# A two-block network with expert layers: where layer two's expert weights land, in which order they are loaded, and three smaller moves

## The chip, the cores and the metric

One core of a Trainium2 chip runs the kernel. The metric is the device time of one launch in microseconds (us); each time shown is a median of several launches. Everything computes in fp32. TensorE (PE in the rows) multiplies, VectorE (DVE) and ScalarE (ACT) work on what lies in SBUF and PSUM, GpSimd (POOL) issues the gathers, SyncE (SP) issues nearly all weight loads.

## The reference, cut to what matters

```python
for l in range(2):                      # first block, D = 1024
    h, hc = modulate(rmsnorm(x)), modulate(rmsnorm(xc))    # x: 512 tokens, xc: 256 context tokens
    p = h @ w_in[l]                     # pc = hc @ (w_in[l][:, :512] if l == 1 else w_in[l])
    q, k = rope(rmsnorm(heads(p)))      # "qa", "qb": 8 heads each; "ka", "kb" also over the context
    x = x + gt1 * merge(global_attention, window_attention, short_conv) @ w_out[l]
    h2 = modulate(rmsnorm(x))
    aff = softmax(h2 @ w_router); gate, idx = top_k(aff, 64)        # each of 16 experts takes 64 tokens
    xs = h2[idx]
    y = (silu(xs @ w_g[e]) * (xs @ w_u[e])) @ w_d[e]                # three 1024 x 1024 weights per expert
    x = x.at[idx].add(gt2 * y * gate)
    # layer 0 does the same for xc (32 tokens per expert); layer 1 has no context output
x = second_block(x)                     # one more attention block: w_in_2, two attentions, w_out_2
```

## The kernel before, in words

Every engine has its own instruction stream; semaphores (`Count`, `event`) join them. The residual `xT` is kept with features on partitions (`xT[:, d, token]`, d = 0 to 7; tokens 0 to 511 are x, 512 to 767 the context). `plan_layer` and `plan_second` write the order of jobs of an attention block by hand, and all engines walk the same list.

**Head of a layer.** A job `("qk", l, name)` makes one 128-row projection, `hs` sums its squares per head, `rot` multiplies by the rotation matrix, and VectorE finishes the rotation with three operations. `pipelined` (L334) interleaves them: behind each job at most one waiting rotation, then the head sum of the job before. The two value products (`v`, L958) come last, and after them the attention begins with score products `S`, which need two free PSUM banks that VectorE clears.

**From layer 0's experts to layer 1.** ScalarE squares the updated `xT`, VectorE adds the squares (`add_part`, L2227), TensorE sums them over partitions with a matmul of ones (L1240), ScalarE takes the root over 512 and over 256 columns (L1525), VectorE the reciprocal (L1905) and the eight products per part (L1900), and ScalarE applies gain and shift (`norm`, L1519). Layer 1's first jobs are `ka` and `kb`, both over 768 tokens.

**Layer 1's experts.** The 16 experts run in four rounds of four. A round is 48 chunks (`r` counts them over all rounds, 0 to 191): gate, up and down weights for two pairs of experts, eight slices of 128 rows each. A chunk is 1 MB, for two experts, and TensorE uses it in eight matmul passes (L1328). Between chunks there are pieces: transposes of gathered tokens (`in`, L1263), of hidden values (`ht`, L1253), and scatter products that add a round's output to `xT` (`out`, L1269). The gathered tokens of round 0 need the tokens chosen by the router (`choose`, L2130) and the token rows that SyncE wrote to DRAM (`write_rows`, L1385); GpSimd issues the gathers (L1423).

**Where chunks land.** SyncE walks one list of chunks in order (L1402), waits for each one's place to be free (`load`, L1361), and issues it. There are six ring places and ten more (`more_ring`, L200). Five of the ten are used once (chunks 6 to 10), and the other eleven places take the rest in turn. Chunks 0 to 5 go into the ring, and so wait until the gate, branch and output weights there have been used. All others wait behind them, and the row writes stand behind chunk 13.

Of the kernel before, what the change touches and what calls it, by code (L numbers as in the profile page):

```python
# [36 lines left out]
MORE = 10  # L37
# [68 lines left out]
def program(nc, x, c, ctx_in, c_ctx, w_ada, b_ada, g_mix, g_ffn, w_in, qg_a, kg_a, qg_b, kg_b, sink_b, conv_w,  # L106
            w_branch, w_out, w_router, w_e_gate, w_e_up, w_e_down, norm_gain_2, w_in_2, q_norm_a_2, k_norm_a_2,
            sinks_a_2, q_norm_b_2, k_norm_b_2, w_out_2, consts, out):
    with ExitStack() as stack:
# [28 lines left out]
        sq = sb("sq", [P, NT])  # L138
        rs = sb("rs", [P, NT])
# [14 lines left out]

        ident = con[:, C_ID:C_ID + P]
# [43 lines left out]
        once = [obuf[:, 0:2 * D], qbuf[:, D:3 * D], hT[:, 4 * D:6 * D], hT[:, 2 * D:4 * D], xT[:, :, NX:NT]]  # L199
        more_ring = once + [obuf[:, 4 * D:6 * D], vbuf[:, 0:2 * D], merged[:, 4 * D:6 * D], merged[:, 2 * D:4 * D], flat[:, 0:2 * D]]  # L200
# [133 lines left out]
        def pipelined(jobs):  # L334
# [42 lines left out]
        def plan_layer(l):  # L377
            first = [("qk", l, "ka"), ("qk", l, "kb")] + [("qk", l, f"{w}{j}") for w in ("qa", "qb") for j in range(4)]
            first += [("v", l, 0), ("v", l, 1)]
            conv = [("conv_b", l, m) for m in range(4)]  # L380
            gates = {br: [(w, l, br, d) for d in range(KD) for w in ("gate", "branch")] for br in range(3)}
            dense = conv + gates[2] + gates[0] + gates[1] + [("rb", l), ("wout", l, 0), ("rr", l)]
            for d in range(1, KD):
                dense += [("wout", l, d), ("lg", l, d - 1)]
            dense.append(("lg", l, KD - 1))
            return pipelined(first) + attention_order(l) + with_modulation(l, dense)
# [3 lines left out]
        def plan_second():  # L390
            first = list(RAW) + [("v", 2, 0)] + [("qk", 2, f"qa{j}") for j in range(2, 4)]
            first += [("qk", 2, f"kb{j}") for j in range(4)] + [("qk", 2, f"qb{j}") for j in range(4)]
            first += [("v", 2, 1), ("v", 2, 2)] + [("silg", 2, d) for d in range(4)]
            return pipelined(first) + attention_order(2) + [("wt", 2, m, t) for m in range(4) for t in range(NX // P)]
# [16 lines left out]
        part_added = event("part_squares_added", [0, NX])  # L411
        xw_ready = event("mixed_in", [j for j in of("wout") if j[1] < DEPTH])
# [182 lines left out]
        def add_chunk(key, dmas):  # L595
            n = len(chunks)
            r = n - LOOPC[1] if 1 in LOOPC else 0
            s = n % RING
            if key[0:2] == ("expert", 1):
                s = n % RING if r < RING else r if r < RING + MORE else in_turn.pop(0)  # L600
                if not RING <= s < RING + len(once):
                    in_turn.append(s)
# [34 lines left out]

        def expert_dst(l, s, e):
# [3 lines left out]
            if s == RING + len(once) - 1:  # L642
                return once[-1][:, 4 * e:4 * e + 4, :]
            place = ring[:, s, :] if s < RING else more_ring[s - RING]
            return place.rearrange("p (e f) -> p e f", e=2)

        def second_weights(s, e, h):

            if s == RING + len(once) - 1:
                return once[-1][:, 4 * e + 2 * h:4 * e + 2 * h + 2, :]  # L650
            return expert_dst(1, s, 0)[:, e, h * 512:(h + 1) * 512]

        def expert_loads(l, i, r):
# [7 lines left out]
            if i == 0 and r == RING + len(once) - 1:  # L661
                return [(e, bass.AP(EXPERT_W[w].tensor, at + e * D * FH, [[FH, P], [NC, 4], [1, NC]])) for e in range(2)]
            return [(0, bass.AP(EXPERT_W[w].tensor, at, [[FH, P], [D * FH, 2], [1, FH]]))]
# [64 lines left out]
        for n, jobs in enumerate((FIRST + PLAN[0], PLAN[1], PLAN[2])):  # L728
            for j in jobs:
                for key in chunk_keys(j):  # L730
                    if key not in chunk_key:
                        add_chunk(key, chunk_dmas(key))
            if n < DEPTH:
                LOOPC[n] = len(chunks)
                for i in range(ROUNDS):
                    for r in range(RLEN):
                        add_chunk(("expert", n, i, r), [((n, e), src) for e, src in expert_loads(n, QUAD * i, r)])
# [93 lines left out]
        def _(pe):  # L831
# [68 lines left out]
            def run(j):  # L900
                kind, l = j[0], j[1]
                if kind == "side":
# [12 lines left out]
                    if k == KD - 1:  # L915
                        part(mm, key)
                        chunk_end[cn] = (full[SIDE], job[key][2])
                elif kind == "xt":
# [243 lines left out]
            def experts_first():  # L1162
# [81 lines left out]
            def experts_second():  # L1244
# [61 lines left out]
                for step in PAIR_STEPS:  # L1306
# [15 lines left out]
                    for h in range(2):  # L1322
                        for e in range(2):
                            s0 = pair * P + e * CX
                            to = ps[e * CX:(e + 1) * CX, b + h * 512:b + (h + 1) * 512]
                            if slot == RING + len(once) - 1:
# [33 lines left out]
        def _(sp):  # L1360
            def load(n):  # L1361
# [4 lines left out]
                elif slot == RING + 4:  # L1366
                    sp.wait_ge(hpre.sem, hpre.at[1, "mix", KD - 1, NX])
                elif slot == RING + 7:
                    sp.wait_ge(xw_ready.sem, xw_ready.at["wout", 1, KD - 1])
                elif slot == RING + 8:  # L1370
                    sp.wait_ge(rows_written, 16 * len(tok_ready.at))
                elif slot == RING + 9:
# [29 lines left out]
            for n in range(end, len(chunks)):  # L1402
                if n == LOOPC[1] + RING + 8:
                    write_rows(1)
                load(n)
# [84 lines left out]
        def _(act):  # L1490
# [28 lines left out]
            def norm(ph, w):  # L1519
                l = ph[0]  # L1520
                if l > 0:
                    for a, e in halves(w):
                        key = ("norm",) + ph + (a,)
                        b = A.read(key)
                        A.do(func(rs[:, a:e], ps[:, b:b + e - a], ACT.Sqrt, bias=epsn[:, 1:2]), rms_ready, key)  # L1525
                        A.release(key)
# [3 lines left out]
                for a, e in halves(w):  # L1530
# [17 lines left out]
            def run(j):  # L1548
# [5 lines left out]
                elif kind == "ns":  # L1554
                    root(rs, ("norm", 0, "mix"), NT, D)
                elif kind == "rsum":
# [108 lines left out]
            def experts_first():  # L1665
# [23 lines left out]
                def squares(h):  # L1689

                    last = ROUNDS - 1
                    for a, e in halves(NT):
# [13 lines left out]
                for i in range(ROUNDS):  # L1706
# [12 lines left out]
                    else:  # L1719
# [3 lines left out]
                        squares(0)  # L1723
                    output(i, 1)
                A.do(func(tmpc[:, 0:1], epsn[:, 1:2], ACT.Sqrt))
                squares(1)
# [59 lines left out]
            for l in range(DEPTH):  # L1786
                norm((l, "mix"), NT)
# [11 lines left out]
        def _(dve):  # L1799
# [102 lines left out]
            def norm(ph, w):  # L1902
                for a, e in halves(w):
                    V.need(rms_ready, ("norm",) + ph + (a,))
                    V.do(v.reciprocal(rs[:, a:e], rs[:, a:e]))  # L1905
                    scaled(ph, a, e, 0, KD)

            def run(j):
                kind, l = j[0], j[1]
                w = width(l, j[2] if kind in ("qk", "hs") else "")  # L1910
                if kind == "ns":
                    V.need(rms_ready, ("norm", 0, "mix"))
                    V.do(v.reciprocal(rs[:, 0:NX], rs[:, 0:NX]))
                elif kind == "acc":
# [265 lines left out]
            def experts_first():  # L2180
# [66 lines left out]
                for n in range(2, 4):  # L2247
                    added(("outc", last, n))
# [48 lines left out]
            for l in range(DEPTH):  # L2297
                if l > 0:
                    norm((l, "mix"), NT)
# [30 lines left out]
```

## Time and profile before

| | |
|---|---|
| median of three runs | 3202.59 us (3202.32 to 3209.05) |
| the profiled execution | 3202.06 us, its span 3200.2 us |
| TensorE busy | 3028.8 us (95% of the span) |
| VectorE, ScalarE, GpSimd busy | 1084.5, 606.6, 33.7 us |
| DMA | 567.83 MB, mean 177 GB/s |
| chain that ended last | PE 85%, DMA 10%, DVE 3% |

The profiled execution is one launch; its span runs from the first to the last instruction, and 1.9 us lie around it. Stages, from the span's start: layer 0's attention to about 960 us, its router and experts to 1665, layer 1's attention to 2329, its router and experts to 2850, and the second block to the end. All times in rows are us from the span's start.

### The profile page before, as it was taken

How to read it: one execution, taken by the hardware profiler on the slowest of the kernel's cores; microseconds unless marked ns; L12 is line 12 of the kernel's file. 1: busy time of each engine (PE TensorE's matmuls, PEld its weight loads, DVE VectorE, ACT ScalarE, POOL GpSimd, SP SyncE). 2: the span in 40 equal slices, each digit the busy share in tenths (PEclk: the TensorE clock that was granted, in tenths of full speed). 3: DMA queues.
4: the chain of work that ended last, by engine and by line, in shares of the span. 5: the costliest groups of instructions: out<-in, count | busy, mean ns of one | idle time of the engine just before them, and what ended most of it. 6: DMA issues, size and time to landing. Idle time of an engine off the chain costs nothing.

```text
span 3200.2 us, 32738 instructions
## 1 busy us (share of the span) xinstructions
PE 3028.8 (95%) x13109; PEld 1418.7 (44%) x13109; DVE 1084.5 (34%) x1612; ACT 606.6 (19%) x1100; POOL 33.7 (1%) x51
## 2 busy tenths in 40 slices
PE   7999999999995999999989999999969988999999
PEld 4565555555552222222224655444422222234547
DVE  4754544555534101010136554011130100127442
ACT  3135520000002110101022354000021001021161
POOL 1000000000000000000000000000000000000000
PEclk9999999999997999999999999999979999999999
DMA  7020014344423998988880200222279999972200
GB/s 244 0 80 14 14 60 143 120 150 133 153 98 111 378 332 316 336 314 316 314 238 0 79 21 32 77 73 75 91 293 409 409 409 409 409 272 67 78 1 27
DMA packets 306125, 567.83 MB, mean 177 GB/s; under 512 B 63432, under 2 KB 141528, under 8 KB 305848
## 3 DMA queue, kind: packets, MB, share of 16 engines
q1 hardware_dynamic: 301760, 554.10, 48.8%
q0 software_dynamic: 3904, 11.59, 1.0%
q8 instruction: 106, 1.74, 0.2%
q14 instruction: 43, 0.35, 0.0%
q10 hardware_dynamic: 312, 0.05, 0.0%
HBM read 558.35 MB, written 7.34 MB: 177 GB/s over the span
## 4 chain that ended last, share of the span: by engine, by line
PE 85%; DMA 10%; DVE 3%; issue 1%; SPq 1%; ACT 1%; POOL 0%; DVEq 0%; ACTq 0%; POOLq 0%
PE ps L897 35%; PE ps L1224 11%; PE ps L1231 5%; PE ps L1328 5%; PE ps L913 5%; PE ps L1079 3%; PE ps L1091 3%; PE ps L1125 3%; DMA ring<-in_w_e_down 2%; PE ps L966 2%; PE ps L1183 2%; PE ps L933 2%; PE ps L1269 2%; DMA ring<-in_w_e_up 2%; DMA ring<-in_w_e_gate 1%; DMA obuf<-in_w_e_down 1%
## 5 line engine op out<-in xcount | busy, mean ns | idle before, releaser
L897 PE MATMUL ps<-hT,ring 128*128 128x512 f32 (+1 forms) x2080 | 774.5, 530 | 5.5 <-ACT hT L1495 5.5
L897 PEld LDWEIGHTS ps<-hT,ring 128*128 128x128 f32 x2080 | 396.1, 191 | 371.0 <-issue 350.8
L1224 PE MATMUL ps<-ring,hT 128*64 128x512 f32 x1536 | 367.2, 605 | 2.3 <-ACT hT L1495 1.7
L1328 PE MATMUL ps<-ring,hT 128*64 128x512 f32 x816 | 195.1, 610 | 25.0 <-DMA ring<-in_w_e_down 15.8
L1224 PEld LDWEIGHTS ps<-ring,hT 128*64 128x64 f32 x1536 | 95.9, 136 | 226.7 <-issue 218.8
L1231 PE MATMUL ps<-ring,hT 128*32 128x512 f32 x1536 | 184.7, 598 | 0.0
L913 PE MATMUL ps<-hT,ring 128*128 128x512 f32 (+1 forms) x448 | 181.7, 534 | 0.7 <-DVEq L1480 0.7
L1495 ACT ACTIVATE prob<-ps 128x512 f32<-128x512 f32 (+1 forms) x67 | 46.5, 693 | 677.6 <-PE ps L897 677.6
L1495 ACT ACTIVATE prob<-prob,nms 128x768 f32<-128x768 f32 (+5 forms) x224 | 159.1, 710 | 25.1 <-DVE nms L2057 15.0
L897 PE MATMUL ps<-merged,ring 128*128 128x512 f32 (+1 forms) x416 | 155.7, 530 | 2.5 <-issue 2.2
L1091 PE MATMUL ps<-con,prob 128*128 128x128 f32 x872 | 140.7, 283 | 7.5 <-DVE merged L2081 6.5
L897 PE MATMUL ps<-obuf,ring 128*128 128x512 f32 (+1 forms) x384 | 143.2, 522 | 0.0
L1091 PEld LDWEIGHTS ps<-con,prob 128*128 128x128 f32 x872 | 96.8, 141 | 96.4 <-issue 80.4
L1495 ACT ACTIVATE hT<-ps,mod,amp 128x256 f32<-128x256 f32 x96 | 50.8, 529 | 382.7 <-PE ps L1263 195.8
L2188 DVE SCALAR_TENSOR_TENSOR xT<-ps,mod,xT 128x512 f32<-128x512 f32 x32 | 24.0, 751 | 285.7 <-PE ps L1183 285.7
L1328 PEld LDWEIGHTS ps<-ring,hT 128*64 128x64 f32 x816 | 53.4, 138 | 147.7 <-issue 96.7
L2259 DVE SCALAR_TENSOR_TENSOR xT<-ps,mod,xT 128x512 f32<-128x512 f32 x40 | 30.0, 751 | 260.1 <-PE ps L1269 259.6
L897 PEld LDWEIGHTS ps<-merged,ring 128*128 128x128 f32 x416 | 77.7, 190 | 78.3 <-issue 75.4
L1079 PE MATMUL ps<-kbuf,obuf 64*128 64x256 f32 (+2 forms) x576 | 103.2, 473 | 5.7 <-DVEq L1480 5.4
L1632 ACT COPY merged<-ps 128x512 f32<-128x512 f32 (+1 forms) x128 | 71.6, 559 | 176.3 <-PE ps L1091 134.0
L1984 DVE TENSOR_TENSOR prob<-prob,ps 128x768 f32<-128x768 f32 (+1 forms) x32 | 26.3, 822 | 227.5 <-PE ps L897 227.4
L897 PEld LDWEIGHTS ps<-obuf,ring 128*128 128x128 f32 x384 | 72.6, 190 | 65.1 <-issue 62.0
(283 smaller groups left out, 2903.2 us busy)
## 6 DMA issues: line engine op xcount, KB each, us to landing
ring<-in_w_e_gate SPq DMA_DIRECT2D x128, 512.0 KB, 6.6
ring<-in_w_e_up SPq DMA_DIRECT2D x128, 512.0 KB, 6.3
ring<-in_w_e_down SPq DMA_DIRECT2D x128, 512.0 KB, 6.6
ring<-in_w_in SPq DMA_DIRECT2D x49, 1024.0 KB, 5.5
ring<-in_w_ada SPq DMA_DIRECT2D x48, 1024.0 KB, 6.9
ring<-in_w_e_gate SPq DMA_DIRECT2D x38, 1024.0 KB, 18.4
ring<-in_w_e_up SPq DMA_DIRECT2D x32, 1024.0 KB, 18.5
ring<-in_w_e_down SPq DMA_DIRECT2D x32, 1024.0 KB, 18.8
```

The costliest lines, as they stand in the source:

```text
L897: mm = pe.matmul(ps[:, b + a:b + e], lhs[:, k, :], rhs[:, k, a:e], start=k == 0, stop=k == nk - 1)
L913: mm = pe.matmul(ps[:, BANK[SIDE]:BANK[SIDE] + hi - lo], ring3(slot)[:, k, m % 2 * P:(m % 2 + 1) * P], h3[:, k, lo:hi], start=k == 0, stop ...
L933: mm = pe.matmul(ps[:, b:b + CH], o2[:, k, t * P:(t + 1) * P], ring3(slot)[:, k, :], start=k == 0, stop=k == KD - 1)
L966: mm = pe.matmul(ps[:, b + t * n:b + (t + 1) * n], h3[:, k, t * P:(t + 1) * P], ring3(slot)[:, k, m * P:m * P + n], start=k == 0, stop=k = ...
L1079: mm = pe.matmul(ps[:, b[a] + c0:b[a] + c0 + w], q[r, u["g"], u["q0"]:u["q0"] + P], k[r, u["kj"], k0:k0 + w], start=True, stop=True)
L1091: mm = pe.transpose(ps[:, o:o + P], scored(j[1], j[2], a, u)[:, m * P:(m + 1) * P], ident)
L1125: mm = pe.matmul(out_, v(tiles[m], col), exp_, start=m == 0, stop=m == len(tiles) - 1, tile_position=(0, a * HD))
L1224: mm = pe.matmul(ps[e * CX:(e + 1) * CX, b + sub * 512:b + (sub + 1) * 512], lhs[:, k, s0:s0 + CX], expert_dst(0, slots[sub], e)[:, k % 2, :],
L1231: mm = pe.matmul(ps[e * CC:(e + 1) * CC, b + 1024:b + 1536], lhs[:, k, s0:s0 + CC], expert_dst(0, slots[e // 2], e % 2)[:, k % 2, :], star ...
L1328: mm = pe.matmul(to, lhs[:, k, s0:s0 + CX], second_weights(slot, e, h), start=k == 0, stop=k == KD - 1, tile_position=(0, e * CX))
L1495: return sc.activation(o, i, f, **kw)
L1632: A.do(sc.copy(*turned_to(j)), tb_done[r], j)
```

## The change

Four edits. (1) **Places and order of layer 1's expert chunks.** There are now twelve extra places in three classes. Four early ones are free before the output projection: two pieces of `obuf`, `vbuf`, and the context columns of `xT`. Four late ones are free in or after the router: two pieces of `merged` and two made of `pr` with `sq` and `rs`. Four are used once. Chunks 0 to 3 go to the early places, 4 to 9 to the ring, 10 to 13 to the late places, and then these fourteen places take chunks in turn. Chunks 19, 23, 27 and 38 go to the four places used once, and SyncE issues them right behind chunk 3. The row writes stand behind chunk 10. The place in `xT` takes each of its chunks in two DMAs of 1 KB lines, which happened once before and now happens every fourteenth chunk; the last late place takes two DMAs of 4 KB lines.

(2) **Norm of layer 1, x tokens.** TensorE sums the squares per token (four tokens' blocks, two columns each), ScalarE and VectorE take root and reciprocal of four numbers per partition, VectorE builds four diagonal blocks, a matmul of ones spreads them over all partitions, and VectorE multiplies `xT` by that PSUM bank.

(3) **Norm of layer 1, context tokens, and job order.** A job `nc` behind layer 1's first job does the context's sum, root, reciprocal and products. The first jobs are now `qa0`, `nc`, `qa1`, `ka`, `kb`.

(4) **Rotations.** In layers 0 and 1 a value product lets all waiting rotations go behind it, so the last but one query's rotation runs after the first value product, no longer after the second.

```diff
-        once = [obuf[:, 0:2 * D], qbuf[:, D:3 * D], hT[:, 4 * D:6 * D], hT[:, 2 * D:4 * D], xT[:, :, NX:NT]]
-        more_ring = once + [obuf[:, 4 * D:6 * D], vbuf[:, 0:2 * D], merged[:, 4 * D:6 * D], merged[:, 2 * D:4 * D], flat[:, 0:2 * D]]
+        early_places = [obuf[:, 4 * D:6 * D], obuf[:, 2 * D:4 * D], vbuf[:, 0:2 * D], [xT[:, 0:4, NX:NT], xT[:, 4:8, NX:NT]]]
+        late_places = [merged[:, 4 * D:6 * D], merged[:, 2 * D:4 * D], flat[:, 0:2 * D], [flat[:, 2 * D:3 * D], sqrs[:, 0:D]]]
+        once_places = [hT[:, 2 * D:4 * D], qbuf[:, D:3 * D], hT[:, 4 * D:6 * D], obuf[:, 0:2 * D]]
+        ONCE_AT = (19, 23, 27, 38)
...
-                if len(rots) > 1:
+                while len(rots) > (0 if j[0] == "v" and l < 2 else 1):
...
+            if l == 1:
+                first = first[2:4] + first[0:2] + first[4:]
...
+                first.insert(1, ("nc", l))
...
+        def second_place(r):
+            if r in ONCE_AT:
+                return RING + EARLY + LATE + ONCE_AT.index(r)
+            if r == 0:
+                n = len(chunks)
+                in_turn.extend(range(RING, RING + EARLY))
+                in_turn.extend((n + k) % RING for k in range(RING))
+                in_turn.extend(range(RING + EARLY, RING + EARLY + LATE))
+            in_turn.append(in_turn.pop(0))
+            return in_turn[-1]
...
-                for a, wd in ((0, NX), (NX, NC)):
-                    pe.wait_ge(part_added.sem, part_added.at[a])
-                    b = begin(("norm", 1, "mix", a))
-                    part(pe.matmul(ps[:, b:b + wd], ones[:, :], h3[:, 0, a:a + wd], start=True, stop=True), ("norm", 1, "mix", a))
+                b = begin(("nsum", 1))
+                for t in range(4):
+                    mm = pe.matmul(ps[:, b + 2 * t:b + 2 * t + 2], h3[:, 0, t * P:(t + 1) * P], ones[:, 0:2], start=True, stop=True)
+                need(factor_ready, 1)
+                part(pe.matmul(ps[:, b:b + NX], ones[:, :], sq[:, 0:NX], start=True, stop=True), ("norm", 1, "mix", 0))
...
-            for n in range(end, len(chunks)):
-                if n == LOOPC[1] + RING + 8:
+            for n in range(end, LOOPC[1] + EARLY):
+                load(n)
+            for r in ONCE_AT:
+                load(LOOPC[1] + r)
+            for n in range(LOOPC[1] + EARLY, len(chunks)):
+                if n == LOOPC[1] + EARLY + RING + 1:
                     write_rows(1)
...
+                V.do(v.reciprocal(rtok[:, 0:4], rtok[:, 0:4]))
+                V.do(v.tensor_tensor(sq[:, 0:NX].rearrange("p (t f) -> p t f", f=P), ident.unsqueeze(1).broadcast_to([P, 4, P]),
+                                     rtok[:, 0:4].unsqueeze(2).broadcast_to([P, 4, P]), ALU.mult), factor_ready, 1)
+                for d in range(KD):
+                    V.do(v.tensor_tensor(h3[:, d, 0:NX], xT[:, d, 0:NX], ps[:, b:b + NX], ALU.mult), hpre, (1, "mix", d, 0))
```

## Rows read from the trace of the kernel before

**Rows 1.** Stretches: busy (count) of PE, PEld, DVE, ACT, POOL; PEclk, DMA, GB/s.

```profile
2358.90:2400.00 41.10, 32.62 (x140) 10.84 (x142) 1.22 (x1) 6.83 (x10) 3.84 (x4) 0.83 0.79 289
...
2400.00:2825.60 425.60, 381.04 (x1566) 116.95 (x1562) 40.72 (x47) 35.91 (x46) 3.75 (x4) 0.99 1.03 409
...
193.00:199.00 6.00, 3.69 (x13) 2.06 (x14) 2.68 (x5) 2.05 (x4) 0.00 (x0) 0.72 1.10 349
...
2330.50:2346.00 15.50, 5.11 (x43) 4.24 (x42) 12.30 (x32) 7.01 (x8) 0.00 (x0) 0.76 1.04 400
```

**Rows 2.** Timeline of SyncE (start us, us, operation) before layer 1's experts.

```profile
2259.20 68.44 SPq L1383 DMA_DIRECT2D ring<-in_w_e_gate  x6
...
2327.69 0.47 SPq L1383 DMA_DIRECT2D obuf<-in_w_e_gate  x1
...
2340.86 3.39 SPq L1388 DMA_DIRECT2D token_rows<-merged  x4
...
2372.18 11.81 SPq L1383 DMA_DIRECT2D ring<-in_w_e_gate  x6
```

**Rows 3.** Timeline around the first gathers, layer 1, then layer 0.

```profile
2354.61 0.17 DVE L2140 TENSOR_SCALAR idx<-chosen 128x8 uint32<-128x8 f32 x1
...
2360.85 0.98 POOL L1426 DMA_INDIRECT merged<-token_rows,idx  x1 [0.30 <-issue]
...
2366.99 1.09 PE L1263 MATMUL ps<-con,merged 128*128 128x128 f32 x4 [13.01 <-DMA merged<-token_rows,idx]
...
1009.03 0.17 DVE L2140 TENSOR_SCALAR idx<-chosen 128x4 uint32<-128x4 f32 x1
...
1017.82 1.51 PE L1174 MATMUL ps<-con,merged 128*128 128x128 f32 x6 [9.79 <-DMA merged<-token_rows,idx]
```

**Rows 4.** Timeline of TensorE at the end of layer 1's experts.

```profile
2825.68 1.94 PE L1328 MATMUL ps<-ring,hT 128*64 128x512 f32 x8 [0.52 <-DMA ring<-in_w_e_down]
...
2840.30 1.94 PE L1328 MATMUL ps<-merged,hT 128*64 128x512 f32 x8
...
2850.98 1.02 PE L1296 MATMUL ps<-merged,ring 128*128 128x512 f32 x2
```

**Rows 5.** Section 6 of the page: DMA issues, KB each, median us to landing.

```profile
ring<-in_w_in SPq DMA_DIRECT2D x49, 1024.0 KB, 5.5
```

**Rows 6.** Timeline of TensorE at layer 1's start, and the router's token sums.

```profile
1665.24 1.12 PE L1240 MATMUL ps<-hT,ones 128*128 128x512 f32 x2 [0.39 <-DVE hT L2231]
...
1674.30 23.61 PE L897 MATMUL ps<-hT,ring 128*128 128x512 f32 x64 [4.27 <-ACT hT L1495]
...
2329.73 1.05 PE L1135 MATMUL ps<-ones,qbuf 128*128 128x2 f32 x8 [0.54 <-DVE qbuf L2017]
```

**Rows 7.** Timeline of VectorE at layer 1's start, and the router's reciprocal.

```profile
1669.14 3.35 DVE L1905 RECIPROCAL rs<-rs 128x512 f32<-128x512 f32 x1
...
1672.53 5.78 DVE L1900 TENSOR_TENSOR hT<-xT,rs 128x512 f32<-128x512 f32 x8
...
2331.63 0.18 DVE L2153 RECIPROCAL lsum<-lsum 128x4 f32<-128x4 f32 x1 [1.95 <-ACT lsum L1495]
```

**Rows 8.** The view of stretches, for the granted clock (PEclk).

```profile
1669.80:1680.00 10.20, 5.93 (x8) 2.50 (x8) 9.89 (x10) 6.89 (x9) 0.00 (x0) 0.51 0.00 0
...
195.00:198.40 3.40, 3.09 (x9) 1.50 (x10) 0.26 (x3) 1.05 (x3) 0.00 (x0) 0.50 1.10 348
```

**Rows 9.** Timeline of TensorE, attention's start, layer 0, then layer 1.

```profile
187.28 1.88 PE L1068 MATMUL ps<-obuf,con 128*128 128x512 f32 x4
...
195.31 2.93 PE L1079 MATMUL ps<-kbuf,obuf 64*128 64x512 f32 x8 [2.53 <-DVEq L1480]
...
1798.82 2.52 PE L1079 MATMUL ps<-kbuf,obuf 64*128 64x512 f32 x8 [2.89 <-DVEq L1480]
```

**Rows 10.** Timeline of VectorE there, layer 0: each rotation's first operation.

```profile
188.41 0.69 DVE L1953 TENSOR_TENSOR prob<-ps,con 128x512 f32<-128x512 f32 x1 [4.57 <-PE ps L1068]
...
190.70 0.69 DVE L1953 TENSOR_TENSOR prob<-ps,con 128x512 f32<-128x512 f32 x1
```

More of the change, by code:

```diff
@@ L393, in plan_second @@
             first += [("v", 2, 1), ("v", 2, 2)] + [("silg", 2, d) for d in range(4)]
[L394 removed]
+            return pipelined(2, first) + attention_order(2) + [("wt", 2, m, t) for m in range(4) for t in range(NX // P)]
         PLAN = {0: plan_layer(0), 1: plan_layer(1), 2: plan_second()}
@@ L593, in program, with add_chunk @@
         chunk_key = {}
-        def add_chunk(key, dmas):
-            n = len(chunks)
[L597 to L602, printed above, removed]
+        def second_place(r):
[8 more added lines that the diff above has]
+            return in_turn[-1]
+        def add_chunk(key, dmas, s=None):
+            n = len(chunks)
+            s = n % RING if s is None else s
             chunk_prev.append(last_in[s])
@@ L641, in expert_dst, with expert_loads @@
                 return ring[:, s, e * 1024:(e + 1) * 1024].rearrange("p (k f) -> p k f", k=2)
[L642 to L645, printed above, removed]
+            place = ring[:, s, :] if s < RING else places[s - RING]
+            return place[e] if s in SPLIT else place.rearrange("p (e f) -> p e f", e=2)
         def second_weights(s, e, h):
[L649 to L653, printed above, removed]
+            place = expert_dst(1, s, e)
+            if s == IN_XT:
+                return place[:, 2 * h:2 * h + 2, :]
+            return (place if s in SPLIT else place[:, e, :])[:, h * 512:(h + 1) * 512]
+        def expert_loads(l, i, r, s):
             if l == 0:
@@ L660, in expert_loads @@
             at = i * (D * FH) + ((E + 2 * pair) * D + k * P) * FH
-            if i == 0 and r == RING + len(once) - 1:
-                return [(e, bass.AP(EXPERT_W[w].tensor, at + e * D * FH, [[FH, P], [NC, 4], [1, NC]])) for e in range(2)]
+            if s in SPLIT:
+                line = [[NC, 4], [1, NC]] if s == IN_XT else [[1, FH]]
+                return [(e, bass.AP(EXPERT_W[w].tensor, at + e * D * FH, [[FH, P]] + line)) for e in range(2)]
             return [(0, bass.AP(EXPERT_W[w].tensor, at, [[FH, P], [D * FH, 2], [1, FH]]))]
@@ L736, in program @@
                     for r in range(RLEN):
-                        add_chunk(("expert", n, i, r), [((n, e), src) for e, src in expert_loads(n, QUAD * i, r)])
+                        s = second_place(i * RLEN + r) if n else None
+                        add_chunk(("expert", n, i, r), [((n, e), src) for e, src in expert_loads(n, QUAD * i, r, s)], s)
         def load_params(eng, l):
@@ L917, in run @@
                         chunk_end[cn] = (full[SIDE], job[key][2])
+                elif kind == "nc":
+                    pe.wait_ge(part_added.sem, part_added.at[NX])
+                    b = begin(("norm", 1, "mix", NX))
+                    part(pe.matmul(ps[:, b:b + NC], ones[:, :], h3[:, 0, NX:NT], start=True, stop=True), ("norm", 1, "mix", NX))
                 elif kind == "xt":
@@ L1517, in root, with norm @@
                 A.release(key)
-            def norm(ph, w):
+            def norm(ph, w, parts):
                 l = ph[0]
[L1521 to L1526, printed above, removed]
                 last_rs[0] = (hpre, ph + (KD - 1, halves(w)[-1][0]))
@@ L1529, in norm @@
                 A.need(ada_done, ("adag", l, SH1 // 8) if l else ("adft", 0, 0))
-                for a, e in halves(w):
+                for a, e in parts:
                     for d in range(KD):
@@ L1687, in sigmoid, with squares @@
                          first_sig, (i, half))
-                def squares(h):
+                def squares(h, sides):
                     last = ROUNDS - 1
-                    for a, e in halves(NT):
+                    for a, e in sides:
                         for d in range(4 * h, 4 * h + 4):
@@ L1722, in experts_first @@
                         output(i, 0)
-                        squares(0)
+                        squares(0, halves(NT))
                     output(i, 1)
                 A.do(func(tmpc[:, 0:1], epsn[:, 1:2], ACT.Sqrt))
-                squares(1)
+                squares(1, [(0, NX)])
+                b = A.read(("nsum", 1))
+                A.do(func(rtok[:, 0:4], ps[:, b:b + 8].rearrange("p (t z) -> p t z", z=2)[:, :, 0], ACT.Sqrt, bias=epsn[:, 1:2]),
+                     rms_ready, ("norm", 1, "mix", 0))
+                A.release(("nsum", 1))
+                squares(1, [(NX, NT)])
             def experts_second():
@@ L1786, in _ @@
             for l in range(DEPTH):
-                norm((l, "mix"), NT)
+                norm((l, "mix"), NT, halves(NT)[0:2 - l])
                 for j in PLAN[l]:
@@ L1913, in run @@
                     V.do(v.reciprocal(rs[:, 0:NX], rs[:, 0:NX]))
+                elif kind == "nc":
+                    V.need(rms_ready, ("norm", 1, "mix", NX))
+                    V.do(v.reciprocal(rs[:, NX:NT], rs[:, NX:NT]))
+                    scaled((1, "mix"), NX, NT, 0, KD)
                 elif kind == "acc":
```

52 lines of the change are left out of this document (32 added, 20 removed).

## The prediction

> **What bounds the kernel now.** I read the page first, then the table of stretches, then the timelines of the stages that the change touches. TensorE is busy nearly everywhere. Three places are not bound by it.
>
> The first is layer 1's experts. From 2400.0 to 2825.6 the DMA engines are full (share 1.03, 409 GB/s) while TensorE is busy only 381.04 of 425.60 us [rows 1]. TensorE's last wait for a weight there is for chunk 185, at 2825.68; behind it the scatter pieces make TensorE the slower one [rows 4]. So this stage ends when the loads reach chunk 185, and it gains only what the loads gain: an earlier start, or fewer holes. There are holes: from 2358.9 to 2400.0 the rate is only 289 GB/s [rows 1]. At the start of it the queue has nothing to do, and later SyncE waits for places to come free, because five of the ten extra places are never refilled.
>
> The second is the way from layer 0's experts into layer 1. TensorE starts the sum of squares at 1665.24 and the first projection at 1674.30, 9.06 us later [rows 6]. VectorE's reciprocal over 512 columns (3.35 us) and its eight products fill much of it [rows 7], and TensorE then runs at half its clock until 1680 (granted 0.51, the 1.2 GHz level) [rows 8].
>
> The third is the start of the attention in layers 0 and 1: TensorE idles 2.53 and 2.89 us before the second pair of score products [rows 9], because VectorE first finishes two rotations [rows 10].
>
> **The expert loads (edit 1).** What starts them. Now the big burst of prefetch begins only at 2327.69, when the output projection has used the ring [rows 2]. The row writes stand behind it, issued from 2340.86 [rows 2], and the gathers of token rows end late: the index is ready at 2354.61 + 0.17 = 2354.78, yet TensorE's first use of gathered rows is at 2366.99 [rows 3]. In layer 0, where nothing else was in the queue, the same way took 1017.82 - 1009.20 = 8.62 us for three gathers [rows 3]; one gather takes 0.30 + 0.98 = 1.28 us of issue, so two need 7.34 us. With the change eight chunks (0 to 3 and the four used once) go out from about 2264, under the output projection, the ring's six as before, and chunk 10 at 2328. The row writes follow with little in front of them, so the index sets the gathers: they land at 2354.78 + 7.34 = 2362.1, 4.9 us earlier. SyncE then resumes with chunks 12 and 13, where today the steady stream resumes at 2372.18 [rows 2].
>
> How far ahead. Count bytes at 2400. Now: 14 chunks of 1.049 MB are in before 2358.9 (14.68 MB), and 289 GB/s over 41.1 us adds 11.88 MB; four gathers of 0.524 MB are in that, so 24.46 MB are chunks. Changed: 16 chunks are in (16.78 MB: 0 to 11 and the four). A lone load of 1 MB lands after 5.5 us [rows 5] and takes 2.56 us at 409 GB/s, so bytes flow from 2362.1 + 2.9 = 2365.0, and 35.0 us at 409 GB/s give 14.32 MB, less two gathers (1.05). Does SyncE find free places? It issued six loads in 11.81 us at the pace of TensorE's first chunks [rows 2], under 2.56 us each; fourteen places in turn, and four chunks already there, leave no hole where it waits today. That is 30.05 MB, 5.6 MB or 13.7 us ahead.
>
> What it costs. The place in `xT` takes lines of 1 KB. Twelve of chunks 14 to 185 go there (chunk 17 first). A stretch of 1 KB lines in a full queue ran at 349 GB/s [rows 1], so 1 MB takes 3.01 us and not 2.56: 0.45 us each, 5.4 us in all. From below the price is nothing: a stretch that holds the one such load of today ran at 400 GB/s [rows 1]. From above it is a lone load, 5.5 - 2.56 = 2.9 us. The full queue is the nearest row. The last late place uses 4 KB lines in two DMAs and is taken at nothing, since the queue is full behind it; it cannot gain, and its bound above is the same 2.9. The Trainium skill, page "DMA: Bandwidth & Descriptors", section "Why small descriptors are slow (HBM only)", counts about three extra bus cycles per packet beside one per 32 bytes. By that 1 KB lines cost 35/32 against 131/128, some 0.18 us a chunk, and the edit would give 11.5 us; the row of 349 GB/s shows more than twice that, and the row decides.
>
> Gain: 13.7 - 5.4 = 8.3 us. TensorE can follow: it has 44.6 us of idle time between 2400.0 and 2825.6. Late next is the second block's first weight. It goes to the ring place whose last user is now chunk 190, so SyncE issues it when those products end, 2840.30 + 1.94 = 2842.24 in today's frame [rows 4]; with 5.5 us it lands at 2847.7, and TensorE wants it at 2850.98: 3.2 us to spare, no cost.
>
> **The norm (edits 2 and 3).** From 1665.24: sums per token 1.05, like the router's [rows 6]; root of four numbers, about 0.3 (estimate, between the reciprocal's 0.18 [rows 7] and 0.69 for 512 columns); reciprocal 0.18; diagonal blocks, 128x512, as one of the eight products, 0.72; spreading matmul 1.12 [rows 6]; five handovers of some 0.06. That makes 3.7, so VectorE's products begin at 1668.9 instead of 1672.53. A context piece's additions (about 1 us) run on VectorE while TensorE sums or spreads, so they cost nothing unless the handovers take longer than that. From the first product to TensorE's start stays 1674.30 - 1672.53 = 1.77: start at 1670.7, a gain of 3.6 us. Reading PSUM instead of SBUF I take at nothing: the rotation's first operation reads PSUM over 512 columns in 0.69 [rows 10].
>
> Clock: 1674.30 to 1680.0 at half speed loses 2.85 us today. The longest idle time becomes 1.9 us, with two matmuls between, instead of 4.27. From below nothing comes back, from above 2.85; I take 2.2, nearer the upper end, since all idle times shrink. The context's sum now stands in TensorE's busy time: 0.9 (at most 1.12). Its root, reciprocal, products and scaling (about 11 us) lie under `qa0`'s end and `qa1` and the first 512 columns of `ka`, some 15 us; without that cover they would cost up to 4 us. Sum: 3.6 + 2.2 - 0.9 = 4.9 us.
>
> **The rotations (edit 4).** One of two rotations leaves VectorE's way: 190.70 - 188.41 = 2.29 us [rows 10]. Its matmul moves ahead of the second value product and delays that by half of 1.88 = 0.94 [rows 9]. VectorE is idle during that product. So the second scores come 1.35 us earlier in each layer, 2.7 us in all. Idle then is 1.2 and 1.5 us. The clock now falls there (0.50 from 195.0 [rows 8]) and the scores take 2.93 and 2.52 us, about twice the 1.5 us at the full 2.4 GHz. If the clock stays up that is 1.4 + 1.0 us more; bounds nothing and 2.4. I take it whole, since little over half of the idle time is left: 5.1 us.
>
> **The sum.** 8.3 + 4.9 + 5.1 = 18.3 us. The profiled execution took 3202.06 us, 1.86 of it around the span, and the median of the runs is 0.53 above it. 3202.06 - 18.3 = 3183.8, so I say 3184.
>
> **Rivals.**
> *The lead is eaten (0.10).* 1 KB lines cost 1.15 us each in the mixed stream, the queue refilling badly behind them: 12 x 1.15 = 13.8, edit 1 gives nothing, and the time is 3192. For it: the price is a bound from another stage. Against: the full queue hides a single load's latency.
> *Slower (0.05).* Each pass through `xT` runs like a lone load, 2.9 us dearer, because its two half loads don't overlap their neighbours: 35 us lost against 13.7 won, and with 10.0 from edits 2 to 4 the time is 3202.1 - 10.0 + 21.3 = 3213. It decides from (13.7 + 10.0)/12 = 2.0 us a pass. Against: 400 GB/s in the stretch that holds such a load. The same page of the Trainium skill, section "Measured (HBM→SBUF, 128 partitions, SWDGE, issued from GpSimd)", wants 1 MiB per DMA for three quarters of the peak, and these are halves; that speaks for this rival, and the 400 GB/s speak against the rule in a full queue.
> *The change doesn't do what it says (0.09).* The gathers don't land earlier, because something other than the queue held them: edit 1 loses 4.9 us, time 3189. Against: layer 0's 8.62 us.
> *A new wait at the end (0.06).* The second block's first weight lands late. If it came as late as 13 us after its issue, behind other loads, TensorE waits 10 us, time 3194. Against: nothing is ahead of it in the queue by then but chunk 191.
>
> **How the numbers follow.** My forecast has 0.70. Its own range: edit 1 between 5 and 11, the norm 3.8 to 5.5, the rotations 2.7 to 5.1, so 11.5 to 21.6 less, 3180 to 3191. I open the lower end to 3177 (1 KB lines free) and the upper to 3193, which takes in the first and third rival. Measurement tells 0.2% (6.4 us) from no change: faster, under 3196, has my forecast, most of the first, third and fourth rival, 0.89; within 0.2% gets 0.06 from their tails; slower 0.05.
>
> **What would show it.** Edit 1: eight expert loads issued between 2264 and 2275, gathers landing some 7.3 us after the index, no stretch under 400 GB/s after the first 5 us of the stream except through `xT` loads, and the wait for chunk 185 some 8 us earlier within the stage. Edit 2: first projection about 5.5 us after the sums. Edit 3: no wait in `ka` for the context. Edit 4: under 1.6 us of idle before the second scores, at full clock. Wrong it would be if loads stall in the stream, or if the first projection of the second block waits for DMA.

## The result, and the profile after

The changed kernel takes 3185.13 us (median of five runs, 3183.87 to 3190.59) against 3202.40; the ratio is 0.9949, interval 0.9938 to 0.9961, so 16 us less (12 to 20). The forecast was 3184, from 3177 to 3193. The profiled execution took 3183.87 us, its span is 3182.0; before it was 3202.06 and 3200.2, 18.2 us more.

The same events in the two traces, each timed from its own span's start in us, give an account of where the time went:

| event on TensorE | before | after | moved by | in this stretch |
|---|---|---|---|---|
| end of layer 0's second value product, less the rotation that moved ahead of it | 187.28 | 186.03 | -1.25 | -1.25, nothing of the diff |
| transposes behind the second scores, layer 0 | 198.18 | 194.20 | -3.98 | -2.73, edit 4 |
| sums of squares, layer 1 [rows 6] | 1665.24 | 1660.47 | -4.77 | -0.79, nothing of the diff but 0.1 of edit 4 |
| first projection [rows 6] | 1674.30 | 1665.94 | -8.36 | -3.59, edits 2 and 3 |
| end of layer 1's second value product, corrected the same way | 1790.43 | 1782.68 | -7.75 | +0.61, edits 2 and 3 |
| transposes behind the second scores, layer 1 | 1801.27 | 1791.09 | -10.18 | -2.43, edit 4 |
| router's token sums [rows 6] | 2329.73 | 2318.86 | -10.87 | -0.69, edit 4: products behind the scores ran at half clock before |
| last wait for a weight, chunk 185 [rows 4] | 2825.68 | 2807.53 | -18.15 | -7.28, edit 1 |
| first product of the second block [rows 4] | 2850.98 | 2832.84 | -18.14 | 0 |

That is 7.3 for edit 1, 3.0 for the norm, 5.9 for the rotations and 1.9 in places that the diff does not touch; forecast were 8.3, 4.9, 5.1 and nothing. Such differences come with the launch: in a second profile of the changed kernel (a0_again, below) the second scores of layer 0 begin at 194.04, 1.3 us later than here.

The rotations. Timeline of TensorE in the changed kernel (start us, us, operation, in brackets the idle time and what ended it), layers 0 and 1, to be read beside [rows 9]:

```profile
186.97 1.02 PE L1092 MATMUL ps<-obuf,con 128*128 128x512 f32 x2
...
192.71 1.56 PE L1103 MATMUL ps<-kbuf,obuf 64*128 64x512 f32 x8 [1.08 <-DVEq L1513]
...
1783.62 1.02 PE L1092 MATMUL ps<-obuf,con 128*128 128x512 f32 x2
1785.61 1.56 PE L1103 MATMUL ps<-kbuf,obuf 64*128 64x512 f32 x8 [0.96 <-issue]
...
1789.60 1.56 PE L1103 MATMUL ps<-kbuf,obuf 64*128 64x512 f32 x8 [0.52 <-DVEq L1513]
```

One rotation stands behind the value product, not two. The second scores wait 1.08 and 0.52 us (2.53 and 2.89 before). In layer 1 another 0.96 us of idle time stands before the first scores, so TensorE idles 1.48 us there in all; the forecast was 1.2 and 1.5. The eight products take 1.56 us, and the granted clock of the stretch is 1.00 (layer 0, first line of the view of stretches below).

The norm. Timeline of TensorE, beside [rows 6]:

```profile
1660.47 1.05 PE L1264 MATMUL ps<-ones,hT 128*128 128x2 f32 x8 [0.39 <-DVE hT L2267]
1662.95 1.12 PE L1268 MATMUL ps<-sq_rs,ones 128*128 128x512 f32 x2 [1.42 <-DVE sq_rs L2286]
1665.94 10.10 PE L917 MATMUL ps<-hT,ring 128*128 128x512 f32 x16 [1.87 <-ACT hT L1528]
1675.88 0.59 PE L941 MATMUL ps<-hT,ones 128*128 128x256 f32 x2
```

and of VectorE, beside [rows 7]:

```profile
1661.99 0.18 DVE L2285 RECIPROCAL lsum<-lsum 128x4 f32<-128x4 f32 x1 [0.53 <-ACT lsum L1528]
1662.20 0.69 DVE L2286 TENSOR_TENSOR sq_rs<-con,lsum 128x512 f32<-128x512 f32 x1
...
1664.18 5.74 DVE L2291 TENSOR_TENSOR hT<-xT,ps 128x512 f32<-128x512 f32 x8 [0.25 <-PE ps L1268]
```

From the sums to the first projection 5.47 us pass (9.06 before). But that projection takes 10.10 us; the next of the same size takes 7.03. So 3.07 us are lost to the clock (2.85 before).

The experts. SyncE's timeline, beside [rows 2]:

```profile
2253.43 0.88 SPq L1411 DMA_DIRECT2D obuf<-in_w_e_gate  x2
...
2262.85 1.26 SPq L1411 DMA_DIRECT2D obuf<-in_w_e_down  x1
2264.16 20.51 SPq L1411 DMA_DIRECT2D ring<-in_w_e_gate  x4
...
2323.54 4.38 SPq L1416 DMA_DIRECT2D token_rows<-merged  x4
...
2351.70 0.90 SPq L1411 DMA_DIRECT2D prob<-in_w_e_up  x2
```

The timeline around the first gathers, beside [rows 3]:

```profile
2344.18 0.17 DVE L2176 TENSOR_SCALAR idx<-chosen 128x8 uint32<-128x8 f32 x1
...
2345.14 0.99 POOL L1459 DMA_INDIRECT merged<-token_rows,idx  x1 [366.07 <-DVEq L1517]
...
2351.75 1.09 PE L1291 MATMUL ps<-con,merged 128*128 128x128 f32 x4 [8.20 <-DMA merged<-token_rows,idx]
```

Eight chunks go out from 2253.43, the row writes follow the ring and chunk 10, and the gathered rows are used 7.40 us after the index (12.21 before; 7.34 were forecast).

The view of stretches (busy and count of PE, PEld, DVE, ACT, POOL; PEclk, DMA share, GB/s), the third and fourth answering to [rows 1] and the first two to [rows 8]:

```profile
190.00:199.00 9.00, 7.92 (x37) 3.98 (x36) 4.91 (x10) 5.28 (x10) 0.00 (x0) 1.00 1.10 354
...
1663.80:1676.00 12.20, 10.33 (x18) 4.36 (x18) 7.33 (x13) 7.34 (x10) 0.00 (x0) 0.72 0.00 1
...
2348.00:2389.10 41.10, 36.96 (x158) 12.23 (x160) 3.54 (x4) 6.83 (x10) 1.88 (x2) 0.88 0.94 359
2389.10:2807.50 418.40, 373.19 (x1548) 114.29 (x1544) 38.39 (x44) 35.91 (x46) 3.75 (x4) 1.00 1.03 404
...
2355.00:2365.00 10.00, 10.00 (x42) 2.95 (x40) 0.00 (x0) 2.09 (x4) 0.00 (x0) 0.85 1.01 391
2365.00:2375.00 10.00, 10.00 (x50) 3.20 (x48) 0.00 (x0) 3.60 (x5) 1.88 (x2) 1.00 1.01 365
...
2385.00:2800.00 415.00, 371.62 (x1545) 114.19 (x1542) 40.71 (x47) 34.89 (x45) 3.75 (x4) 1.00 1.03 404
```

The early stretch runs at 359 GB/s (289 before). It still has a hole that the forecast did not have: 391 and 365 GB/s from 2355 to 2375. The long stretch runs at 404 (409 before), with a full queue and TensorE idle for 45 us; the lines of 1 KB are the reason, as e4_no1k and e5_two1k below show.

The end of the experts, TensorE and then SyncE's first weight of the second block:

```profile
2807.53 0.64 PE L1356 MATMUL ps<-prob,hT 128*64 128x512 f32 x1 [0.53 <-DMA sq_rs<-in_w_e_down]
...
2832.84 1.02 PE L1324 MATMUL ps<-merged,ring 128*128 128x512 f32 x2
...
2824.13 11.14 SPq L1411 DMA_DIRECT2D ring<-in_w_in  x9
```

A load of that matrix lands 5.3 us after its issue in this profile, so at 2829.4, some 3.4 us before its use: no wait.

### The profile page after: what moved, and what is told of

The parts are those of the page before. It is cut to its first block, busy times and chain, and to the rows that moved or that the text cites. A ratio compares the mean times of both kernels' runs of the same rounds, so it can differ in the third digit from the quotient of the medians.

```text
span 3182.0 us, 32784 instructions
## 1 busy us (share of the span) xinstructions
PE 3022.8 (95%) x13117; PEld 1417.6 (45%) x13117; DVE 1081.8 (34%) x1613; ACT 606.2 (19%) x1100; POOL 33.8 (1%) x51
## 3 DMA queue, kind: packets, MB, share of 16 engines
HBM read 558.35 MB, written 7.34 MB: 178 GB/s over the span
## 4 chain that ended last, share of the span: by engine, by line
PE 86%; DMA 8%; DVE 3%; issue 1%; ACT 1%; SPq 0%; POOL 0%; DVEq 0%; ACTq 0%; POOLq 0%
PE ps L917 35%; PE ps L1248 11%; PE ps L1356 6%; PE ps L1255 6%; PE ps L933 5%; PE ps L1103 3%; PE ps L1115 3%; PE ps L1149 3%; PE ps L990 2%; PE ps L1207 2%; PE ps L1297 2%; PE ps L957 2%; DMA ring<-in_w_e_down 1%; DMA obuf<-in_w_e_gate 1%; PE ps L1085 1%
## 5 line engine op out<-in xcount | busy, mean ns | idle before, releaser
L1248 PE MATMUL ps<-ring,hT 128*64 128x512 f32 x1536 | 366.9, 605 | 1.7 <-ACT hT L1528 1.7
L1248 PEld LDWEIGHTS ps<-ring,hT 128*64 128x64 f32 x1536 | 95.9, 136 | 226.0 <-issue 218.0
L1356 PE MATMUL ps<-ring,hT 128*64 128x512 f32 x640 | 150.1, 601 | 17.1 <-DMA ring<-in_w_e_down 11.1
L2093 DVE CUSTOM_DVE_ANT_0 prob<-ps,zero 128x768 f32<-128x768 f32 (+1 forms) x80 | 68.1, 851 | 86.2 <-PE ps L1103 78.6
```

The costliest lines, as they stand in the source:

```text
L1248: mm = pe.matmul(ps[e * CX:(e + 1) * CX, b + sub * 512:b + (sub + 1) * 512], lhs[:, k, s0:s0 + CX], expert_dst(0, slots[sub], e)[:, k % 2, :],
L2093: V.do(v.tensor_tensor_reduce(scored(j[1], j[2], a, u), ps[:, b + u["lo"]:b + u["hi"]], mask, -SCALE, least, ALU.add, ALU.min, stats(nms, ...
```

## The experiments

In brackets behind a measured time stand its ratio to the kernel before, run beside it, and the 95% interval of that ratio. For edit 1 the measure is the stage: from the router's token sums to the last wait for a weight, in each profile.

| kernel | sums | last wait | stage |
|---|---|---|---|
| before | 2329.73 | 2825.68 | 495.95 |
| e2_norm (old places) | 2326.78 | 2821.82 | 495.04 |
| e3_rots (old places) | 2321.77 | 2817.66 | 495.89 |
| e7_rows | 2328.55 | 2821.47 | 492.92 |
| after | 2318.86 | 2807.53 | 488.67 |
| a0_again (after, once more) | 2321.12 | 2809.87 | 488.75 |
| e1_places | 2328.65 | 2817.05 | 488.40 |
| e6_warm (new places) | 2317.74 | 2806.30 | 488.56 |
| e4_no1k | 2320.95 | 2805.96 | 485.01 |
| e5_two1k | 2324.27 | 2818.33 | 494.06 |
| e8_both | 2317.71 | 2800.31 | 482.60 |
| e9_turn | 2325.26 | 2823.80 | 498.54 |

Old places give 495.6 on the mean of three, new ones 488.6 of four, so edit 1 is worth 7.0 us. (Where a text on record says "the page's count of bus cycles", it is the Trainium skill's section that the prediction names.)

**Edit 1 alone (e1_places).** The kernel before with the new places and the new order, its norm and rotations as they were.

> Edit 1 alone on the kernel before. Theory (its stage ends when the loads reach chunk 185; the changed profile's stage is 7.3 us shorter, 10.87 earlier at its start and 18.15 at its end): 3202.4 - 7.3, about 3195. If the whole effect hangs together with the other edits, because earlier layers move where the burst begins, it differs from that by more than 2 us. Rival, the lead is eaten: 3202. The rest of the kernel should stand as before: first projection of layer 1 some 9.06 us after the sums, clock at half behind it.

Measured 3195.27 against 3203.43 (0.9973, 0.9964 to 0.9983), so 8.2 us with an interval from 5 to 12; its stage is 7.2 us shorter than the old ones. The effect stands alone, and the lead is not eaten.

**Edits 2 and 3 alone (e2_norm).** The kernel before with the norm by four numbers per partition, the job `nc` and the new job order.

> Edits 2 and 3 alone on the kernel before. By the profile of the changed kernel they are worth 3.6 (earlier start) - 0.43 (context sum in TensorE's time) - 0.2 (clock lost as before), so 3.0 us: 3199.4. As predicted, with the clock back: 4.9 us, 3197.5. If the clock falls by the idle time in this place, the first projection takes 10.1 us here too; if its fall in the changed kernel was chance, it takes 7.0.

Measured 3199.37 against 3203.43 (0.9987, 0.9978 to 0.9996), so 4.1 us with an interval from 1 to 7, which holds both 3.0 and 4.9: the time alone does not decide, the trace does. Timeline of TensorE, the spreading matmul and the first projection:

```profile
1666.13 2.08 PE L1254 MATMUL ps<-sq,ones 128*128 128x512 f32 x2 [1.42 <-DVE sq L2267]
1670.07 9.80 PE L903 MATMUL ps<-hT,ring 128*128 128x512 f32 x16 [1.87 <-ACT hT L1509]
```

The projection takes 9.80 us here too, so the fall of the clock behind this norm is no chance of one launch. The spreading matmul takes 2.08 us here and 1.12 in the changed kernel's profile: in this launch the clock was down already behind the first idle time of 1.42 us, and the first projection starts 6.41 us after the sums (1663.66), not 5.47.

**Edit 4 alone (e3_rots).**

```diff
-                if len(rots) > 1:
+                while len(rots) > (0 if j[0] == "v" and l < 2 else 1):
```

> Edit 4 alone on the kernel before. Theory: 2.7 us from the shorter wait and 2.4 us from the clock that stays up, 5.1 us: 3197.3; second score products after 1.1 and 0.5 us of idle, in 1.56 us each. Rival, only the wait is won and the clock falls elsewhere: 2.7 us, 3199.7.

Measured 3195.58 (0.9976, 0.9964 to 0.9987), so 7.9 us with an interval from 4 to 12. Its timeline:

```profile
192.88 1.56 PE L1079 MATMUL ps<-kbuf,obuf 64*128 64x512 f32 x8 [1.08 <-DVEq L1480]
...
1792.50 1.56 PE L1079 MATMUL ps<-kbuf,obuf 64*128 64x512 f32 x8 [1.43 <-DVEq L1480]
```

The wait and the clock are both won, so the rival falls. The wait before layer 1's second scores is 1.43 us here and 0.52 with the other edits, but the difference is not won: there the first scores wait 0.96 us, here 0.17, so TensorE idles 1.48 and 1.60 us in all.

**No 1 KB lines in the stream (e4_no1k).** The changed kernel with the place in `xT` used once.

```diff
-            in_turn.append(in_turn.pop(0))
-            return in_turn[-1]
+            s = in_turn.pop(0)
+            if s != IN_XT:
+                in_turn.append(s)
+            return s
```

> The changed kernel with the place in xT used once, for chunk 3; the other thirteen places take the rest in turn, so no line of 1 KB in the stream. By the predicted price (0.45 us for each of 12 passes) 5.4 us faster than the changed kernel, by its profile (404 against 409 GB/s over the stream) 5.2: 3185.1 - 5.2, about 3180, with the last wait for a weight some 5 us earlier within the stage. By the page's count of bus cycles (0.18 each) 2.2 us faster, 3183. If thirteen places are too few, SyncE waits for a place and the rate falls under 405 GB/s: no gain or a loss.

Measured 3181.84 (0.9931, 0.9917 to 0.9944), the stage 3.6 us shorter than with the place. The view of stretches:

```profile
2365.00:2375.00 10.00, 10.00 (x48) 3.19 (x46) 0.00 (x0) 2.41 (x4) 1.87 (x2) 1.00 0.89 313
2385.00:2800.00 415.00, 374.27 (x1558) 115.23 (x1554) 40.72 (x47) 34.90 (x45) 3.75 (x4) 1.00 1.03 409
```

The rate is 409 GB/s over 415 us, which is 5.1 us against 404. But with thirteen places SyncE waits longer early on: 313 and not 365 GB/s in ten microseconds are 1.3 us. The place is worth having at the start only.

**The changed kernel once more (a0_again).** No edit; run beside e5_two1k, e6_warm and e8_both.

> The changed kernel as it is, beside the three that follow. About 3186 against 3203 for the kernel before. If the fall of the clock behind the norm is the rule, its first projection of layer 1 takes about 10 us again; if it was chance, 7.0. One by one the edits gave 8.2 + 4.1 + 7.9 = 20.2 us; if they are independent, this comes out near 3183.

Measured 3185.96 against 3203.69 (0.9942, 0.9928 to 0.9955). The sum of the single edits, 20.2, lies within the interval (14 to 23), so no dependence is shown. Its first projection, from TensorE's timeline:

```profile
1668.60 9.68 PE L917 MATMUL ps<-hT,ring 128*128 128x512 f32 x16 [1.87 <-ACT hT L1528]
```

**Twice the 1 KB lines (e5_two1k).** A second early place in `obuf`, its pieces interleaved so that a line is 1 KB.

```diff
+        lined = obuf[:, 2 * D:4 * D].rearrange("p (k e f) -> p k e f", e=2, f=NC)
...
+        ONE_KB = (IN_XT, RING + 1)
...
-                line = [[NC, 4], [1, NC]] if s == IN_XT else [[1, FH]]
+                line = [[NC, 4], [1, NC]] if s in ONE_KB else [[1, FH]]
```

> The changed kernel with a second early place (the piece of obuf behind chunk 1) also loaded in two DMAs of 1 KB lines, so twelve more such chunks up to chunk 185. By the rate of the changed kernel (404 against 409 GB/s, 0.43 us a chunk) 5 us slower than it, some 3191, at a rate of about 399 GB/s. By the page's count of bus cycles (0.18) 2 us, 3188. By the price of a lone load (2.9 each) 35 us, 3221.

Measured 3191.81 (0.9959, 0.9946 to 0.9973), 5.9 us above a0_again. The view of stretches:

```profile
2385.00:2800.00 415.00, 369.59 (x1530) 113.54 (x1526) 40.72 (x47) 33.84 (x44) 3.74 (x4) 1.00 1.04 399
```

The stage is 5.5 us longer for twelve chunks, 0.45 us each: the price that the prediction took. A lone load's 2.9 us is out. By the three bus cycles per packet of the Trainium skill, page "DMA: Bandwidth & Descriptors", section "Why small descriptors are slow (HBM only)", the price would be 0.18, an estimate that the prediction worked out; with 0.45 the traces do not agree.

**TensorE kept busy in the norm (e6_warm).** The extra products are read by nobody.

```diff
-                need(factor_ready, 1)
                 b = begin(("norm", 1, "mix", 0))
+                for t in range(5):
+                    pe.matmul(ps[:, b:b + P], ones[:, :], ones[:, :], start=True, stop=True)
+                need(factor_ready, 1)
...
+                if key == ("qk", 1, "qa0"):
+                    for t in range(7):
+                        pe.matmul(ps[:, b:b + P], ones[:, :], ones[:, :], start=True, stop=True)
```

> The changed kernel with matmuls that nobody reads in TensorE's two idle times of the norm: five of 128 columns behind the token sums and seven behind the spreading matmul. If the idle times (1.42 and 1.87 us) make the clock fall, it stays up, the first projection takes 7.0 instead of 10.1 us, and the kernel is 3.1 us faster than the changed one. If the clock falls for another reason, no difference; if the extra matmuls delay the spreading matmul, up to 0.5 us slower.

Measured 3182.61 (0.9933, 0.9920 to 0.9947), 3.4 us below a0_again. Timeline of TensorE:

```profile
1663.29 1.36 PE L1271 MATMUL ps<-ones 128*128 128x128 f32 x10
1664.86 1.12 PE L1273 MATMUL ps<-sq_rs,ones 128*128 128x512 f32 x2 [0.20 <-DVE sq_rs L2291]
1665.94 1.80 PE L912 MATMUL ps<-ones 128*128 128x128 f32 x14
1667.76 7.13 PE L920 MATMUL ps<-hT,ring 128*128 128x512 f32 x16
```

and the view of stretches:

```profile
1665.90:1676.00 10.10, 10.08 (x35) 5.29 (x35) 7.49 (x13) 8.33 (x12) 0.00 (x0) 1.00 0.00 1
```

The sums to the first projection still take 5.4 us, the granted clock stays at 1.00, and the projection takes 7.13 us. So work in the two idle times is enough to keep the clock up, and that gives the whole of the term that the change left on the table.

**Both (e8_both).** e6_warm's products, and the `xT` place dropped after its second chunk.

```diff
+            if s != IN_XT or r < 4:
+                in_turn.append(s)
```

> The matmuls of e6_warm, and the place in xT dropped after its second chunk (3 and 17), so that the early stream has its fourteenth place and the later stream no line of 1 KB. Against the changed kernel: 3.1 from the clock, and 5.1 - 0.43 from eleven passes at full rate: 7.8 us, about 3178, faster than both kernels. If the hole of e4_no1k between 2365 and 2375 (313 against 365 GB/s, 1.3 us) had nothing to do with the missing place, it gives only 6.5.

Measured 3176.72 (0.9918, 0.9905 to 0.9932): 9.2 us below a0_again, faster than both kernels. The view of stretches:

```profile
2388.00:2800.30 412.30, 373.01 (x1546) 114.93 (x1542) 38.40 (x44) 35.91 (x46) 3.76 (x4) 1.00 1.03 409
```

The stage is 6.0 us shorter than e6_warm's. Eleven chunks at 0.45 are 5.0; where the last microsecond comes from is open.

**The row writes alone (e7_rows).** The kernel before with one number changed.

```diff
-                if n == LOOPC[1] + RING + 8:
+                if n == LOOPC[1] + RING + 3:
```

> The kernel before, only with the row writes issued behind expert chunk 8 instead of 13, so three chunks used once stand ahead of them and five behind. If the late row writes hold the gathers, as predicted, rows land before the index is ready, the gathered rows come 7.3 us after the index instead of 12.2, and the stage is up to 4.9 us shorter: 3203.5 - 4.9, some 3199; somewhat less if the five chunks behind the rows keep the queue busy until the gathers. Rival, the queue of chunk loads holds the gathers: no difference.

Measured 3199.67 against 3202.54 (0.9992, 0.9983 to 1.0001), not told from no change by time alone; the stage is 2.7 us shorter than the mean of the old ones. The timeline around the gathers, and below it the first gather of the kernel before:

```profile
2353.88 0.17 DVE L2140 TENSOR_SCALAR idx<-chosen 128x8 uint32<-128x8 f32 x1
...
2354.83 0.99 POOL L1426 DMA_INDIRECT merged<-token_rows,idx  x1 [366.08 <-DVEq L1484]
...
2363.72 1.09 PE L1263 MATMUL ps<-con,merged 128*128 128x128 f32 x4 [10.48 <-DMA merged<-token_rows,idx]
```

```profile
2359.56 0.99 POOL L1426 DMA_INDIRECT merged<-token_rows,idx  x1 [369.63 <-DMA token_rows<-merged]
```

GpSimd now starts 0.78 us after the index, as in the changed kernel (0.79). In the kernel before it started 4.78 us after it, when the row writes had landed. So the rows no longer hold it. But TensorE gets the gathered rows 9.67 us after the index, between 12.21 and 7.40. Behind the row writes SyncE issued six chunks here (9 to 14, from 2337.66 on), and the DMA engines ran full at 408 GB/s from 2354 to 2362, while the gathers were under way; in the changed kernel they had nothing to do from 2339 to 2345. That the queued chunks slow the gathers fits this, though it was not tried by itself. So the early rows are worth 2.54 of the 4.81 us, and the rest goes with the empty queue. The prediction put all of it on the late row writes; in the changed kernel both causes are gone, so its sum held.

**The four chunks in their own turn (e9_turn).**

```diff
-            for r in ONCE_AT:
-                load(LOOPC[1] + r)
...
-                if n - LOOPC[1] not in ONCE_AT:
-                    load(n)
+                load(n)
```

> The changed kernel with chunks 19, 23, 27 and 38 issued in their own turn, no longer right behind chunk 3. Theory: the stage ends when the loads reach chunk 185, so four chunks (4.19 MB) that are not in before the stream cost 4.19 MB / 409 GB/s = 10.3 us: 3196. Rival: what is loaded ahead is given back, since TensorE has 44 us of idle time in the stage or since SyncE waits for places early in the stream: under 3 us slower, 3186 to 3189.

Measured 3196.43 (0.9982, 0.9973 to 0.9991), some 10 us above the changed kernel; the stage is 9.9 us longer, and its end is still a wait for a weight:

```profile
2823.80 0.64 PE L1356 MATMUL ps<-prob,hT 128*64 128x512 f32 x1 [0.53 <-DMA sq_rs<-in_w_e_down]
```

What is loaded ahead is kept to the end at nearly its full price of 10.3.

## Why the prediction was right, step by step

*What bounds the experts.* Right, and shown: e9_turn takes 4.19 MB from the lead and gets 9.9 us, e8_both takes the slow lines away and gets 6.0, while the stage's last wait stays a DMA each time.

*Edit 1, 8.3 forecast, 7.0 measured.* The price of the 1 KB lines was right (0.45 a chunk, e5_two1k), so was the gathers' time (7.40 against 7.34). The lead of 13.7 was too large: 7.0 + 5.4 make 12.4. In 2348.0 to 2389.1, 359 GB/s are 14.75 MB; by the table of DMA queues for that stretch 1.89 MB of them are gathers and 12.85 MB chunks. The forecast had 14.32 less two gathers, 13.27. The 0.42 MB between them are 1.0 us. They are missing from 2355 to 2375, at 391 and 365 GB/s and not 409. There SyncE waits for TensorE to be done with a place (17.3 us in nine waits from 2351 to 2375), and the one 1 KB chunk of that stretch, which the price holds already, takes a part. So the forecast's "leave no hole where it waits today" did not quite hold: fourteen places leave a small hole, thirteen a larger one (e4_no1k).

*The norm, 4.9 forecast (3.8 to 5.5), 3.0 measured.* The start of the first projection was right in the two profiles of the changed kernel: 3.59 against 3.6. So was the cover of the context's part; no wait for it stands in the first projections, and its sum cost 0.43, not 0.9. The step that failed is the clock: "I take 2.2, nearer the upper end, since all idle times shrink." It gave nothing: 3.07 us lost against 2.85. Two idle times of 1.42 and 1.87 us with one short matmul between them (the spreading) brought the clock down in all six profiles of this norm without the extra products. In four of the six (e2_norm, e4_no1k, e5_two1k, e9_turn) the spreading matmul itself took 2.07 or 2.08 us and not 1.12, and the first projection started 6.4 us after the sums: there the first idle time was enough, and the clock took some 0.9 us of the earlier start as well. e6_warm shows that the 2.2 and more were there to be had.

*The rotations, 5.1 forecast (2.7 to 5.1), 5.9 in the profile, 7.9 (4 to 12) alone.* The wait won was right: TensorE idles 1.24 us around the first and second scores of layer 0 and 1.48 of layer 1, against 1.2 and 1.5 forecast. That the clock stays up was right in both layers, and it also sped up the products behind the scores (0.7 us in layer 1), a gain that the forecast did not have. But this term is not the same in every launch (below).

*The sum.* It came out 18.3 in the forecast and 18.2 between the two profiled executions partly by luck: 1.0 too much in edit 1 (7.3 by these two profiles) and 1.9 in the norm stand against 0.8 too little in the rotations and 1.9 us that the second launch gained where the diff changes nothing. The medians differ by 17.3 and 17.7, the ratio's interval allows 12 to 20. The rivals are out: the lines cost 0.45, the gathers land earlier, and nothing waits at the end. The last rival's price was miscounted besides: a weight that comes 13 us after 2842.24 is 4.3 us late for 2850.98, not 10, so its time was 3188.

## What to carry to other kernels

Where a stage is bound by loads to its last chunk, the bytes that are in before it starts count at nearly the full rate (9.9 of 10.3 us here), and one awkward place in a ring costs its price in every round: use such a place for the first fill and leave it out afterwards. Where a chain of small steps leaves TensorE idle in short pieces, shortening them may not bring the clock back; fill them with products nobody reads and look at the granted clock. Where a gather depends on a write, look at both sides of the write in the queue: what stood ahead of it held the gather's start by 4 us here, and the gather itself was slower with chunks queued behind the write.

## What was not expected of the hardware

The same idle time does not bring the clock down in every launch. In e2_norm and e1_places the code up to the second scores of layer 0 is the same, and both wait 2.53 us there. TensorE's timeline in e2_norm:

```profile
194.61 2.93 PE L1089 MATMUL ps<-kbuf,obuf 64*128 64x512 f32 x8 [2.53 <-DVEq L1494]
```

and in e1_places:

```profile
194.21 1.56 PE L1093 MATMUL ps<-kbuf,obuf 64*128 64x512 f32 x8 [2.53 <-DVEq L1499]
```

The first took about twice as long as the second, half the clock against the full one. Part of the spread between runs of one kernel goes with the clock: the five of the changed kernel had a mean granted clock of 0.988 where they took 3183.9 to 3185.1 us, and 0.986 where they took 3189.9 and 3190.6; 0.002 of 3185 us are 6.4 us, which is what a busy TensorE loses by them. It is only a part: a run of a0_again at 0.986 took 3187.1 us, and of the 22 runs of the kernel before beside e1_places one at 0.982 took 3202.9 and five at 0.986 took 3201.4 to 3203.8. A single profile can carry some two microseconds of luck, whatever its source: the two profiles of the changed kernel are 2.3 us apart at the router's token sums (2318.86 and 2321.12).
